# Reordering a weight stream: row units among the early heads, conditioning units among the late ones

## The chip, the cores and the metric

The kernel runs on the eight NeuronCores of one Trainium2 chip. Every core runs the same program on its own share of the tokens and reads all the weights for itself; the cores exchange nothing. The metric is the device time of the slowest core, in microseconds (us). Of three timed runs of the kernel before, the median is 1174.86 us (1161.59 to 1223.01).

## The reference

One decoder layer in float32 (D_MODEL 2048, 8 heads of 128, D_FF 5632), for 256 prompt tokens and 8 sequences of 8 new tokens with 256 cached ones each. Cut to what matters here:

```
mod = silu(c) @ w_ada + b_ada                   # conditioning: shift1, scale1, gate1, shift2, scale2, gate2
u   = x * (1 + scale1) + shift1
q,k,v,f (attention)  q,k,v,g (retention)  gA,gB = split(u @ w_in)
oA = forgetting_attention(q, k, v, log_sigmoid(f));  oB = group_norm(retention(q, k, v)) * silu(g)
merged = sigmoid(gA) * (oA @ w_pa) + sigmoid(gB) * (oB @ w_pb)
x  = LN(ALPHA * x + gate1 * (merged @ w_o))
a, b = split((x * (1 + scale2) + shift2) @ w_up);  x = LN(ALPHA * x + gate2 * ((gelu(conv3(a)) * b) @ w_down))
```

The outputs are x, and the new keys, values, forget logits, retention states and convolution tails.

## The kernel before, in words

**The stream.** All big weights are one tensor `w` of 696 chunks, each 128 x 1024 float32 (512 KB). SyncE issues one DMA for each chunk, in order (`load`, L494 to L502), into 13 buffers `raw` (`RAW`); from the merge on, four more (`MORE`) lie where x was. The load of chunk n waits until TensorE has used chunk n - 13 (`LEAVES`), so the stream runs at most 13 chunks ahead of TensorE.

**The units.** `weave()` (L71) lists the units in stream order. There are four kinds that matter here:
- A conditioning unit (`ada`, 24 of them) is eight chunks, multiplied with `c_silu_of`, two tokens wide. A chunk is two matmuls of 512 columns, each on a strip of 32 columns of the array; four strips take turns.
- A row unit (`qr`, `qa`, `gr`, two each; `ga`, `gb`, four each) is eight chunks, multiplied with `rows`, the core's own 42 tokens. A chunk is two matmuls, each on a half of 64 columns of the array.
- A tile unit (`ka`, `va`, `kr`, `vr` of one head h, `TILES`) is two chunks. ScalarE makes a rounded part `w_hi` of the chunk, VectorE the rest `w_lo`, and TensorE does 24 matmuls of 266 columns over the whole array, since every core needs keys and values of all tokens. The split of a chunk stands `LEAD` = 4 chunks ahead in the orders of ScalarE and VectorE, so that it comes behind the copy of the tile that was finished just before it.
- After the heads come `pa`, `pb`, `o` (the merge), then `a`, `b` and `down` (the feed-forward part).

Around head 0 stand `ada0` to `ada8`, `qr0` and `qa0`. From head 1 on, a list `fill` is woven in: a filled tile unit is one tile chunk, four chunks of a fill unit, the other tile chunk, and the last four of the fill unit. Heads 1 and 2 fill all four tiles (40 chunks a head), heads 3 to 7 the first three (32 chunks). The fill list alternates conditioning and row units. What is left of it comes after head 7: 24 chunks.

**The jobs.** `schedule()` (L107) turns the units into one list `SCHEDULE`, which every engine walks in order. Besides chunks it holds work due so many chunks later: a turn (four transposes, L1239) after each row or conditioning unit, and for each head six jobs (`HEAD_JOBS`), five chunks apart (`HEAD_GAP`), for transposes, scores, retention and attention. Head 0 also has the forget logits (`logits`, 32 matmuls `u,f_hl`, then `logits_turned` and `key_bias`). Its six jobs begin at `head_free`, 12 chunks behind its last tile (L165).

**Before the merge** the first merge unit's sums wait on VectorE for all eight gates (`sig_made`), and POOL's `expand` waits for the last gate and tile chunk.

Of the kernel before, what the change touches and what calls it, by code (L numbers as in the profile page):

```python
# [68 lines left out]
def weave():  # L69

    def whole(kind, index, chunks=8):
        return (kind, index, 0, chunks)

    ada = [whole("ada", g) for g in range(24)]
    half = [[(name, 0, c, 1) for name in TILES] for c in range(2)]
    units = [ada[0], ada[4], ada[1], ada[5], ada[2], *half[0][0:2], ada[6], *half[0][2:4], ada[3], ada[7], ada[8]]  # L80
    units += [*half[1][0:2], whole("qr", 0), *half[1][2:4], whole("qa", 0)]
    rows_units = [whole("qr", 1), whole("qa", 1), whole("gr", 0), whole("gr", 1)]
    rows_units += [whole(kind, g) for kind in ("ga", "gb") for g in range(4)]
    fill = [ada[9]]
    for g in range(10, 23):
        fill += [*rows_units[g - 10:g - 9], ada[g]]
    for h in range(1, H):
        for n, name in enumerate(TILES):
            between = fill.pop(0) if n < 3 or h in (1, 2) else None
            units.append((name, h, 0, 1))  # L90
            if between:
                units.append((*between[0:2], 0, 4))
            units.append((name, h, 1, 1))
            if between:
                units.append((*between[0:2], 4, 4))
    units += fill
    pa, pb = ([whole(name, g, 4) for g in range(4)] for name in ("pa", "pb"))
    units += [*pa[0:2], *pb[0:2], pa[2], pb[2], whole("o", 0), pa[3], pb[3]]
    units += [whole("o", 1), whole("o", 2), whole("o", 3), ada[23]]
    for j in range(NFF):  # L100
        units += [whole("a", j), whole("b", j)]
        if j:
            units.append(whole("down", j - 1))
    return units + [whole("down", NFF - 1)]
# [4 lines left out]
KMAJOR = ("o", "down")  # L109
LAST = {"o": 3, "down": NFF - 1}  # L110
UNITS = weave()
HEAD_JOBS = ["rows", "ret_scores", "scores", "ret_out", "probs_t", "attend"]
HEAD_GAP = 5
# [3 lines left out]
def schedule():  # L117

    out, due, n, head_free = [], [], 0, 0

    def at(chunk, *entry):
        due.append((chunk, len(out) + len(due), entry))

    def emit(limit):
        for item in sorted(due):
            if item[0] <= limit:
                out.append(item[2])
                due.remove(item)

    last_before_merge = [u[:2] for u in UNITS].index(("pa", 0)) - 1  # L130
    for number, (kind, index, first, count) in enumerate(UNITS):
        if (kind, index) in (("pa", 0), ("a", 0)):
            emit(1 << 30)
        for c in range(first, first + count):
            out.append(("chunk", n, kind, index, c))
            n += 1
            if kind in KMAJOR and index == LAST[kind] and c % 2:

                g, norm = c // 2, 0 if kind == "o" else 1
                out.append(("rows_of", kind + "_out", g))  # L140

                end = n + 7 - 2 * g
                at(n + 1 + (g == 2), "turn", kind + "_out", g)
                at(n + 1 + (g == 2), "use", kind + "_out", g)
                if g == 0:
                    at(n + 3, "norm_shift", norm)
                for part in {0: [], 1: [0, 1]}.get(g, [g]):
                    at(n + 2 + (g == 2), "norm_part", norm, part)
                    at(end + 1, "norm_sum", norm, part)
                if g == 3:  # L150
                    for k, stage in enumerate(("norm_mean", "norm_std", "norm_scale", "norm_out")):
                        at(n + 5 + k, stage, norm)
            emit(n)
        unit = (kind, index)
        if kind in TILES:
            if first + count == 2:
                out.append(("tile", *unit))
                if kind == "kr":
                    at(n + 1, "rope", "kr", index)
                if kind == "vr":  # L160
                    if index == 0:
                        at(n + 1, "logits", 0)
                        at(n + 3, "logits_turned", 0)
                        at(n + 6, "key_bias", 0)
                        head_free = n + 12  # L165
                    head_free = max(n + 2, head_free)
                    gap = LAST_GAP if index == H - 1 else HEAD_GAP
                    for job in HEAD_JOBS:
                        at(head_free, job, index)
                        head_free += gap  # L170
                    if index == H - 1:
                        at(head_free - gap - 1, "center", 0)
                        at(head_free - gap + 2, "variance", 0)
                        at(head_free - gap + 4, "ob", 0)
        elif kind not in KMAJOR and first + count == CHUNKS_OF.get(kind, 8):
            out.append(("rows_of", *unit))
            at(n + 2, "turn", *unit)
            at(n + 2, "use", *unit)
            at(n + 3, "use2", *unit)
            at(n + 4, "use3", *unit)  # L180
            if kind == "ada" and 4 <= index < 8:
                at(n + 3, "u_f32", index - 4)
                at(n + 4, "u_parts", index - 4)
                at(n + 5, "u_own", index - 4)
            if unit == ("ada", 23):
                at(n + 5, "expand", 1)
        if number == last_before_merge:
            at(n, "expand", 0)
    emit(1 << 30)
    return out  # L190


SCHEDULE = schedule()
CHUNKS = sum(u[3] for u in UNITS)
MERGE0 = next(e[1] for e in SCHEDULE if e[0] == "chunk" and e[2] == "pa")
# [1346 lines left out]
```

## Time and profile before

| | |
|---|---|
| timed runs, median (lowest to highest) | 1174.86 us (1161.59 to 1223.01) |
| the profiled execution, its own time | 1158.88 us |
| its span on the slowest core (core 1) | 1157.0 us |
| spans of all cores | 1149.4 to 1157.0 us |
| TensorE busy | 941.2 us (81%) |
| DMA queue of SyncE, share of 16 engines | 96.9% |
| bytes moved by the core's DMA engines | 374.32 MB |

The page gives busy time and idle time of each engine, and who ended the idle time. For this kernel two views belong together: the rate of the DMA engines by stretch of time, and the times at which TensorE begins each head, since the stream and TensorE are held together by the 13 buffers: either can wait for the other. A DMA share of 1.00 means that all 16 engines were busy.

### The profile page before, as it was taken

The page shows a single profiled execution, that of the slowest core. Times are in us where ns is not written, and L with a number is a line of the kernel's source. Part 1 is how long each engine was busy: PE and PEld are TensorE (multiplying, and loading weights), DVE is VectorE, ACT ScalarE, POOL GpSimd, SP SyncE. Part 2 cuts the span into 40 slices and gives each one's busy share as a digit, 9 for nine tenths or more (in the row PEclk, how much of TensorE's full clock was granted, in tenths as well). Part 3 has the DMA queues.
Part 4 walks back from the last instruction along what each step waited for, and adds up shares of the span by engine and source line. Part 5 has one row for each costly group of instructions (what it writes and reads, how often), then busy time and mean ns, then how long its engine had stood idle before and what let it go on. Part 6 is the DMA issues. An engine that isn't in the chain of part 4 may idle for free.

```text
span 1157.0 us, 12208 instructions; the slowest of 8 cores (1149.4 to 1157.0 us)
## 1 busy us (share of the span) xinstructions
PE 941.2 (81%) x4926; PEld 413.5 (36%) x4926; DVE 184.0 (16%) x370; ACT 180.8 (16%) x357; POOL 138.2 (12%) x275
## 2 busy tenths in 40 slices
PE   5567769999999999999998778777677767776776
PEld 0115146665666576757652112111111111111112
DVE  0001112222223232333221102000000000000003
ACT  0001122332223232223221001100000000000001
POOL 3110221010101010101022000210011101110111
PEclk7888989999999999999999999999999999999998
DMA  8999999999999999999999999999999999999995
GB/s 261 339 316 337 328 334 316 334 324 327 340 325 331 316 319 313 316 319 296 332 330 333 334 332 336 328 337 332 329 339 326 337 329 331 337 329 334 336 326 204
DMA packets 103976, 374.32 MB, mean 324 GB/s; under 512 B 11938, under 2 KB 13518, under 8 KB 103666
## 3 DMA queue, kind: packets, MB, share of 16 engines
q1 hardware_dynamic: 102802, 370.62, 96.9%
q0 software_dynamic: 1120, 2.93, 1.0%
q8 instruction: 39, 0.64, 0.2%
q14 instruction: 15, 0.12, 0.0%
HBM read 371.67 MB, written 1.84 MB: 323 GB/s over the span
## 4 chain that ended last, share of the span: by engine, by line
DMA 58%; PE 39%; DVE 1%; ACT 1%; issue 0%; SPq 0%; POOL 0%; POOLq 0%; DVEq 0%; ACTq 0%
DMA raw<-in_w 58%; PE bank L1130 37%; PE bank L1239 1%; PE bank L1136 1%; DVE w_lo L889 0%; PE bank L1331 0%; ACT w_hi L727 0%; SPq L502 0%; DVE r L889 0%; DVE added L942 0%; ACT k_swap L727 0%; POOL r L569 0%; POOLq L383 0%; ACT q_swap L727 0%; DVE r L973 0%
## 5 line engine op out<-in xcount | busy, mean ns | idle before, releaser
L1130 PE MATMUL bank<-raw,rows 128*64 128x512 f32 x1152 | 298.5, 612 | 80.1 <-DMA raw<-in_w 78.3
L1130 PE MATMUL bank<-raw,c_silu_of 128*32 128x512 f32 x768 | 161.7, 643 | 45.7 <-DMA raw<-in_w 39.0
L1130 PE MATMUL bank<-u_lo,w_hi 128*128 128x266 f32 x512 | 155.3, 303 | 16.4 <-DVE w_lo L889 16.4
L1130 PEld LDWEIGHTS bank<-raw,rows 128*64 128x64 f32 x1152 | 62.3, 135 | 264.3 <-DMA raw<-in_w 196.6
L1130 PE MATMUL bank<-u_hi,w_lo 128*128 128x266 f32 x512 | 149.6, 292 | 0.0
L1130 PE MATMUL bank<-u_hi,w_hi 128*128 128x266 f32 x512 | 149.4, 292 | 0.0
L727 ACT ACTIVATE row_buf<-bank 128x512 f32<-128x512 f32 x76 | 45.2, 595 | 511.9 <-PE bank L1130 511.9
L1130 PE MATMUL bank<-raw,hidden 128*64 128x512 f32 x352 | 94.7, 616 | 36.2 <-DMA raw<-in_w 35.7
L1130 PEld LDWEIGHTS bank<-u_lo,w_hi 128*128 128x128 f32 x512 | 100.1, 196 | 58.8 <-issue 51.0
L889 DVE TENSOR_TENSOR w_lo<-raw,w_hi 128x1024 fp32r<-128x1024 f32 x64 | 81.9, 1291 | 226.7 <-ACT w_hi L727 226.7
L942 DVE TENSOR_REDUCE added<-bank 128x168 f32<-128x336 f32 x41 | 20.8, 507 | 514.8 <-PE bank L1239 514.8
L1130 PEld LDWEIGHTS bank<-u_hi,w_hi 128*128 128x128 f32 x512 | 100.2, 196 | 0.0
L1130 PEld LDWEIGHTS bank<-u_hi,w_lo 128*128 128x128 f32 x512 | 99.9, 195 | 0.0
L727 ACT ACTIVATE w_hi<-raw 128x1024 fp32r<-128x1024 f32 x64 | 66.8, 1052 | 49.9 <-DMA raw<-in_w 49.7
L1130 PEld LDWEIGHTS bank<-raw,c_silu_of 128*32 128x32 f32 x768 | 25.6, 111 | 127.4 <-DMA raw<-in_w 82.7
L1130 PEld LDWEIGHTS bank<-raw,hidden 128*64 128x64 f32 x352 | 17.8, 134 | 104.6 <-DMA raw<-in_w 88.6
L1130 PE MATMUL bank<-raw,merged 128*64 128x512 f32 x128 | 34.5, 617 | 13.5 <-DMA raw<-in_w 13.5
L1239 PE MATMUL bank<-consts,row_buf 128*128 128x128 f32 x260 | 42.5, 287 | 1.6 <-ACT row_buf L727 1.4
L707 POOL COPY a_ext<-s_conv 128x8 f32<-128x8 f32 x11 | 2.1, 191 | 347.1 <-ACTq L820 347.1
L1239 PEld LDWEIGHTS bank<-consts,row_buf 128*128 128x128 f32 x260 | 28.2, 142 | 39.6 <-issue 32.8
L641 POOL TENSOR_SCALAR probs<-probs,smx 42x522 f32<-42x522 f32 x8 | 12.7, 1592 | 196.3 <-DVE smx L1069 196.3
L584 POOL TENSOR_SCALAR x<-x,mod 128x258 f32<-128x258 f32 (+1 forms) x32 | 14.0, 456 | 80.9 <-DVE mod L889 80.9
(225 smaller groups left out, 504.6 us busy)
## 6 DMA issues: line engine op xcount, KB each, us to landing
raw<-in_w SPq DMA_DIRECT2D x696, 512.0 KB, 18.3
x<-in_x SPq DMA_DIRECT2D x1, 2128.0 KB, 22.9
consts<-in_consts SPq DMA_DIRECT2D x1, 1106.5 KB, 23.4
state<-in_state POOLq DMA_DIRECT2D x1, 512.0 KB, 11.0
out_ret_prompt<-state_p SPq DMA_DIRECT2D x1, 512.0 KB, 14.3
out_ret_sample<-state SPq DMA_DIRECT2D x1, 512.0 KB, 14.2
few<-in_few SPq DMA_DIRECT2D x1, 427.2 KB
out_kv_new<-kv_own SPq DMA_DIRECT2D x1, 336.0 KB, 4.4
```

Source lines behind the costliest of these rows:

```text
L584: nc.gpsimd.tensor_scalar(x[:, k, s:t], x[:, k, s:t], mod[:, KD + k, col:col + 1], mod[:, k, col:col + 1], ALU.mult, ALU.add).then_inc(u_f ...
L641: nc.gpsimd.tensor_scalar(probs[:], probs[:], smx[:, 5:6], None, ALU.mult).then_inc(probs_made, 1)
L707: nc.gpsimd.tensor_copy(a_ext[q][:, :, QP:QP + 2], s_conv[:, k, :]).then_inc(hist, 1)
L727: return nc.scalar.activation(out, in_, ACT.Copy, scale=scale)
L889: return nc.vector.tensor_tensor(out, in0, in1, op)
L942: nc.vector.tensor_reduce(both[:], halves, AX.X, ALU.add).then_inc(turn_is_read(unit), 1)
L1130: return nc.tensor.matmul(out, lhsT, rhs, start=start, stop=stop, skip_group_check=True)
L1136: ins = nc.tensor.transpose(out[0:m, c * P:(c + 1) * P], src[:, c * P:c * P + m], c_("ident"))
L1239: ins = nc.tensor.transpose(TURN[n % 2][:, b * P:(b + 1) * P], block, c_("ident"))
```

## The change

`weave()` gives the same 696 chunks in another order, and the first six jobs of head 0 begin 14 chunks behind its last tile instead of 12. The units `qr0` and `qa0`, which stood between tiles of head 0, join the fill list. Head 1 gets qr0, qa0, qr1 and ada9; head 2 qa1, gr0, gr1 and ada10; head 3 ga0, ga1, ga2 and ada11; head 4 ga3, gb0, ada12 and ada13. Heads 5 to 7 get ada14 to ada22, three each. After head 7 stand gb1, gb2 and gb3, where gb3, ada21 and ada22 stood. Heads 3 and 4 now fill all four tiles too (40 chunks). No instruction is added or taken away.

```diff
-    units += [*half[1][0:2], whole("qr", 0), *half[1][2:4], whole("qa", 0)]
-    rows_units = [whole("qr", 1), whole("qa", 1), whole("gr", 0), whole("gr", 1)]
+    units += half[1]
+    rows_units = [whole(kind, g) for g in range(2) for kind in ("qr", "qa")] + [whole("gr", 0), whole("gr", 1)]
     rows_units += [whole(kind, g) for kind in ("ga", "gb") for g in range(4)]
-    fill = [ada[9]]
-    for g in range(10, 23):
-        fill += [*rows_units[g - 10:g - 9], ada[g]]
+    fill = []
+    for k in range(3):
+        fill += [*rows_units[3 * k:3 * k + 3], ada[9 + k]]
+    fill += [*rows_units[9:11], *ada[12:23], *rows_units[11:]]
     for h in range(1, H):
         for n, name in enumerate(TILES):
-            between = fill.pop(0) if n < 3 or h in (1, 2) else None
+            between = fill.pop(0) if n < 3 or h <= 4 else None
...
-                        head_free = n + 12
+                        head_free = n + 14
```

The first place is TensorE in head 7, between the second chunk of `va` and the first of `kr`; `raw` are weight chunks, `c_silu_of` the conditioning input, `rows` the tokens, and the three rows in the middle are the job of the retention output. Before:

```order
L1130 MATMUL bank<-u_hi,w_lo_69 128x266
L1130 MATMUL bank<-raw_57,rows 64x512 x2
L1130 MATMUL bank<-att,vr_rows 128x42 x3
L1130 MATMUL bank<-q_cross,state 128x42
L1130 MATMUL bank<-vr_rows,kr_rows 128x128 x2
L1130 MATMUL bank<-raw_58,rows 64x512 x2
L1130 MATMUL bank<-raw_59,rows 64x512 x2
L1130 MATMUL bank<-raw_60,rows 64x512 x2
L1130 MATMUL bank<-u_lo,w_hi_75 128x266
```

And with the change:

```order
L1131 MATMUL bank<-u_hi,w_lo_69 128x266
L1131 MATMUL bank<-raw_57,c_silu_of 32x512 x2
L1131 MATMUL bank<-att,vr_rows 128x42 x3
L1131 MATMUL bank<-q_cross,state 128x42
L1131 MATMUL bank<-vr_rows,kr_rows 128x128 x2
L1131 MATMUL bank<-raw_58,c_silu_of 32x512 x2
L1131 MATMUL bank<-raw_59,c_silu_of 32x512 x2
L1131 MATMUL bank<-raw_60,c_silu_of 32x512 x2
L1131 MATMUL bank<-u_lo,w_hi_75 128x266
```

The four chunks of a row unit (gb2) became four of a conditioning unit (ada21); the job stands where it stood.

The second place is ScalarE between the last tiles of head 0 and the first of head 1; `kr`, `vr` and `ka` are copies of finished tiles, `w_hi` the splits, `f_t` and `bias` the forget logits, `row_buf` the first step behind a finished unit. Before:

```order
L727 ACTIVATE k_swap<-bank 64x266 x2
L727 ACTIVATE q_ret<-added_104 128x168
L727 ACTIVATE q_swap<-added_104 64x168 x2
L727 ACTIVATE vr_127<-bank 128x266
L831 ACTIVATE f_t<-f_t 128x24
L833 ACT_TABLE_LOAD
L833 ACTIVATE f_t<-f_t 128x24
L727 ACTIVATE w_hi_75<-raw_54 128x1024
L727 ACTIVATE bias<-bank 8x512
L727 ACTIVATE bias_new<-bank 8x10
L727 ACTIVATE row_buf_111<-bank 128x512
L727 ACTIVATE w_hi_76<-raw_59 128x1024
```

And with the change:

```order
L728 ACTIVATE k_swap<-bank 64x266 x2
L728 ACTIVATE vr_127<-bank 128x266
L728 ACTIVATE w_hi_76<-raw_56 128x1024
L832 ACTIVATE f_t<-f_t 128x24
L834 ACT_TABLE_LOAD
L834 ACTIVATE f_t<-f_t 128x24
L728 ACTIVATE bias<-bank 8x512
L728 ACTIVATE bias_new<-bank 8x10
L728 ACTIVATE ka_122<-bank 128x266
L728 ACTIVATE w_hi_77<-raw_61 128x1024
```

The units qr0 and qa0 are gone from here, so the forget logits of head 0 now stand among the first chunks of head 1, and one split stands ahead of them.

## Rows read from the trace of the kernel before

**Rows 1.** The page: span, rate in 40 slices, and the chain that ended last.

```profile
span 1157.0 us, 12208 instructions; the slowest of 8 cores (1149.4 to 1157.0 us)
...
GB/s 261 339 316 337 328 334 316 334 324 327 340 325 331 316 319 313 316 319 296 332 330 333 334 332 336 328 337 332 329 339 326 337 329 331 337 329 334 336 326 204
...
DMA 58%; PE 39%; DVE 1%; ACT 1%; issue 0%; SPq 0%; POOL 0%; POOLq 0%; DVEq 0%; ACTq 0%
```

**Rows 2.** Windows: stretch, length, busy by engine, PEclk, DMA share, GB/s.

```profile
195.00:257.00 62.00, 62.00 (x395) 37.62 (x394) 15.69 (x31) 18.34 (x36) 6.67 (x11) 1.00 0.99 324
257.00:320.00 63.00, 60.96 (x391) 38.48 (x389) 15.91 (x29) 16.40 (x32) 5.66 (x9) 0.97 1.00 336
320.00:373.00 53.00, 50.95 (x351) 33.92 (x347) 16.37 (x26) 15.25 (x29) 7.69 (x9) 1.00 0.99 328
373.00:428.00 55.00, 55.00 (x361) 36.57 (x359) 15.68 (x28) 15.21 (x29) 7.14 (x8) 1.00 1.00 325
428.00:480.00 52.00, 52.00 (x351) 34.64 (x350) 17.26 (x29) 15.23 (x30) 7.14 (x8) 1.00 0.96 313
480.00:535.00 55.00, 55.00 (x360) 36.57 (x359) 15.68 (x28) 15.01 (x29) 7.14 (x8) 1.00 0.98 317
535.00:587.00 52.00, 52.00 (x351) 34.63 (x350) 16.11 (x28) 14.40 (x29) 6.13 (x8) 1.00 0.97 311
640.00:1140.00 500.00, 363.84 (x1460) 85.50 (x1458) 26.53 (x67) 30.36 (x72) 40.64 (x104) 1.00 1.00 333
```

**Rows 3.** Timeline of TensorE: start, length, what; where heads 1 to 7 begin.

```profile
194.79 0.39 PE L1130 MATMUL bank<-u_lo,w_hi 128*128 128x266 f32 x1
...
257.10 0.39 PE L1130 MATMUL bank<-u_lo,w_hi 128*128 128x266 f32 x1
...
320.44 0.39 PE L1130 MATMUL bank<-u_lo,w_hi 128*128 128x266 f32 x1
...
373.47 0.37 PE L1130 MATMUL bank<-u_lo,w_hi 128*128 128x266 f32 x1
...
427.94 0.37 PE L1130 MATMUL bank<-u_lo,w_hi 128*128 128x266 f32 x1
...
480.36 0.37 PE L1130 MATMUL bank<-u_lo,w_hi 128*128 128x266 f32 x1
...
534.83 0.37 PE L1130 MATMUL bank<-u_lo,w_hi 128*128 128x266 f32 x1
```

**Rows 4.** The same timeline: the end of head 7, and the first merge chunks.

```profile
586.91 0.60 PE L1239 MATMUL bank<-consts,row_buf 128*128 128x128 f32 x4
...
614.95 1.51 PE L1130 MATMUL bank<-raw,oa 128*64 128x512 f32 x6
```

**Rows 5.** Loads issued in 480 to 535 us: time to landing.

```profile
DMA to landing us min/median/max: 4.6/7.1/9.6
```

**Rows 6.** Timeline of TensorE: pieces of fill units, four records a chunk.

```profile
363.13 1.92 PE L1130 MATMUL bank<-raw,c_silu_of 128*32 128x512 f32 x16
...
395.41 1.91 PE L1130 MATMUL bank<-raw,c_silu_of 128*32 128x512 f32 x12
...
410.59 2.79 PE L1130 MATMUL bank<-raw,rows 128*64 128x512 f32 x12
```

**Rows 7.** Timeline of TensorE around head 0: idle time in brackets, and what ended it.

```profile
157.66 3.65 PE L1130 MATMUL bank<-raw,rows 128*64 128x512 f32 x16
162.71 1.08 PE L1130 MATMUL bank<-raw,rows 128*64 128x512 f32 x4 [1.40 <-DMA raw<-in_w]
...
171.49 0.59 PE L1130 MATMUL bank<-u_lo,w_hi 128*128 128x266 f32 x1 [3.39 <-DVE w_lo L889]
...
181.59 0.39 PE L1130 MATMUL bank<-u_lo,f_hl 128*128 128x266 f32 x1 [1.18 <-ACT vr L727]
...
185.73 1.94 PE L1130 MATMUL bank<-raw,rows 128*64 128x512 f32 x8
```

**Rows 8.** Waits of TensorE between 180 and 620 us: total, times, longest.

```profile
PE bank L1130 <- DVE w_lo L889: 4.1, 2, 2.0
```

## The prediction

> **What bounds the kernel now.** I read the page first. The chain that ended last is 58% DMA and 39% TensorE [rows 1], so neither alone sets the time, and the question is in which stretch which one does. The rate in slices says where: from slice 20 on it is about 332 GB/s, in slices 14 to 19 (376 to 549 us) it is 313 to 319 and once 296. The windows make this exact. From 640 to 1140 us all 16 engines are busy and move 333 GB/s, while TensorE is busy for 364 of 500 us [rows 2]. That is the pace of the stream: 0.524 MB / 333 GB/s = 1.575 us a chunk, 50.4 us for a head of 32 chunks and 63.0 us for one of 40. In heads 5, 6 and 7 the share falls to 0.96 to 0.98 and the rate to 311 to 317 [rows 2]. Since everything behind 640 us runs at the stream's pace, each microsecond in which the engines have nothing to fetch there is a microsecond of the kernel, and the loss against 333 GB/s is (5 x 53 + 8 x 55 + 20 x 52 + 16 x 55 + 22 x 52) / 333 = 0.8 + 1.3 + 3.1 + 2.6 + 3.4 = **11.2 us** in heads 3 to 7. Heads 1 and 2 are at 324 and 336, together 1.1 us under pace, which I leave as it is.
>
> Why do the engines run dry? The starts of the heads [rows 3, 4] give TensorE's time for each: 62.3, 63.3, 53.0, 54.5, 52.4, 54.5 and 52.1 us for heads 1 to 7. Against 63.0 and 50.4 it loses 2.6, 4.1, 2.0, 4.1 and 1.7 us in heads 3 to 7, 14.5 us in all. TensorE is the slower of the two there, and the buffers took 14.5 - 11.2 = 3.3 us of it before the stream had to wait. Loads in head 6 land 7.1 us (4.6 at least) after issue [rows 5], out of the 13 x 1.575 = 20.5 us that the buffers reach ahead: TensorE's delay has eaten the rest. So heads of 40 chunks are balanced, heads of 32 are too heavy for TensorE, and after head 7 it has slack: 28.0 us for 24 chunks [rows 4] against 37.8 of the stream.
>
> **The change part by part.** No bytes and no instructions come or go; only the balance by stretch changes.
>
> *A row unit against a conditioning unit.* Heads 4 and 6 hold two row units and one conditioning unit, heads 3, 5 and 7 one and two. 54.5 less the mean of 53.0, 52.4 and 52.1 is 2.0 us a swap. By pieces, three row chunks take 2.79 us and three conditioning chunks 1.91 [rows 6]: 0.88 x 8/3 = 2.3 us. I take 2.1. The upper bound is the piece of four conditioning chunks that no job breaks, 1.92 us [rows 6], against 4/3 x 2.79 = 3.7: 1.8 a half, 3.6 a unit. Most halves are broken by a turn or a job, so I stay at the low end.
> Here a rule of the Trainium skill weighs in. TensorEngine Tiling (Array Packing), Theoretical Speedup, gives up to 2x for a small dimension of at most 64 and up to 4x for at most 32, so a conditioning chunk would cost half a row chunk: 3.7 us a unit, where the heads show 2.0. By the rule the whole loss would come back; by the heads most of it.
>
> *Head 0 and head 1.* I follow the lag of TensorE behind the stream, and call it L0 at the start of head 1 before. At the start of head 2 it was L0 - 0.7 (62.3 against 63.0), at head 3 L0 - 0.4, and the stream ran dry from L0 - 0.4 + 3.3 = L0 + 2.9 on. With the change head 2 begins 16 chunks earlier in the stream, without ada10 and qa1 ahead of it. That is 25.2 us of stream, but only 5.1 (8/3 x 1.91) + 7.4 (8/3 x 2.79) + 1.2 (two turns of 0.60 [rows 4]) = 13.7 us of TensorE. The idle time around qr0 and qa0 goes as well, since TensorE no longer catches up with the stream there: 1.40 + 3.39 + 1.18 us [rows 7], and about 1 us, an estimate, for the smaller waits between the chunks of that unit. So the lag at head 2 is L0 - 0.7 + 25.2 - 13.7 - 7.0 = L0 + 3.8, over the limit by 0.9, and by 1.9 if the small pieces stay away from this sum. I book **1.5 us** lost in head 1. The forget logits (4.1 us [rows 7]) and the two jobs behind them move from head 0 into head 1 and are in this sum on both sides. Behind them on TensorE stand qr0 and the tiles of head 1, on ScalarE the copy of ka and its split; these wait no longer than qa0 did.
>
> *Heads 2 and 3* hold three row units and one conditioning unit in 40 chunks. Head 2 had two and two and took 63.3 us, with one wait of 2.0 us for a split [rows 8] behind a short conditioning half after kr; a row half covers it now. 63.3 - 2.0 + 2.1 = 63.4, so 0.4 lost in each. *Head 4* is what head 2 was, with the wait again: 63.3, 0.3 lost. *Head 5* is head 3 with its row unit swapped: 53.0 - 2.1 = 50.9, 0.5 lost. *Heads 6 and 7*: 52.3 - 2.1 = 50.2, nothing lost. With the buffers' reserve used up in head 1, these 1.6 us cost in full.
>
> *After head 7* TensorE has 24 row chunks instead of 8 and 16: 28.0 + 2 x 2.1 to 3.6 = 32 to 35 us, under the stream's 37.8. Two things are hidden by that slack: the extra work, and the later gb3, whose gate must be ready when the first `pa` sums are used. Were the slack gone, each microsecond over 37.8 would delay loads in the same way. POOL's `expand` waits for the last of these chunks now, and waited for ada22 before, which ended at the same place. The last split wait, the one behind kr, stays twice (before: heads 2 and 3; now 4 and 5).
>
> *Sum.* Loss before 11.2, loss left 1.5 + 1.6 = 3.1, gain **8.1 us**. The profiled execution took 1158.9 us, so one like it takes 1158.9 - 8.1 = **1150.8 us**. With the swap at its upper bound and no loss in head 1 it is 1158.9 - 11.2 = 1147.7; with twice the loss left, 1153.9.
>
> **The rivals.**
>
> *A, as summed: 1150.8 us, chance 0.58.* For it: rate and head times tell the same story from two sides.
>
> *B, no gain: 1159 us, 0.17.* The rate falls not because the buffers are full but because TensorE, ScalarE and VectorE are busy on chunks while they land, or because the cores disturb each other. Then the loss moves with the tiles, and these don't change. Against it: head 2 has TensorE as busy as head 5 and runs at 336 GB/s [rows 2]. For it: head 1 is at 324 without an obvious reason.
>
> *C, slower: 1164 us, 0.12.* The four last tile chunks of head 0 now come back to back, and each needs its split. A split that isn't ready costs TensorE up to 3.4 us [rows 7]; four of them are 13.6 us, which fall where the lag is already at its limit, so they go into the stream in full: 1150.8 + 13.6 = 1164.4. The splits of ScalarE and VectorE stand four chunks ahead, which speaks against it. It decides against the change once TensorE is idle for more than 8.1 us over my count between 150 and 260 us.
>
> *D, everything comes back: 1147.7 us, 0.13.* Consecutive conditioning chunks overlap on the array as in the unbroken piece (1.92 us for four, [rows 6]), and a unit costs 3.6 us less than a row unit. Heads 5 to 7 then take 49 us, TensorE catches up there, and head 1 must stay under its limit too. The rule of TensorEngine Tiling above gives this time as well; that heads 3 to 7 differ by only 2.0 a swap speaks against it.
>
> **How the numbers follow.** These times are of one profiled execution. The timed runs lie above it: the lowest by 2.7 us, the median by 16.0. A measured median of the change would so be between 1153.5 and 1166.8; I give 1159, near the middle. The range goes from 1147, where D holds and a run takes no longer than the profiled one, to 1178, which is C nearly with the median's distance (1164.4 + 16.0 = 1180). It leaves out less than 2 in 10. A change of 2% is 23 us, about what a measurement of this kernel can tell from no change, and no case reaches it: faster by over 2% only by scatter of the medians, 0.06, slower 0.03, within 0.91. Against the kernel before on the same chip I expect a ratio of 0.993.
>
> **What would show it.** In the profile of the changed kernel: the rate in the last three heads at 330 GB/s or more with a DMA share of 1.00, head 5 at about 51 us and heads 6 and 7 at about 50; heads 2 and 3 at about 63.4; less idle time of TensorE around 160 to 195 us; the first merge chunk at about 607 us instead of 615.0 [rows 4]; from there on the same 333 GB/s. B is right if the late heads still run under 320 GB/s although their loads land later after issue than 7 us. C is right if TensorE waits for `w_lo` in heads 0 and 1. The sum is wrong in a term if head 1 shows a rate far under 324, for then the reserve ran out much earlier than I count.

## The result: 0.7% faster, with the balance that was forecast and smaller terms

| | before | changed |
|---|---|---|
| median of 34 runs each | 1159.98 us (1157.92 to 1223.01) | 1153.93 us (1151.59 to 1210.29) |
| profiled execution | 1158.88 us | 1154.83 us |
| slowest core's span | 1157.0 us | 1152.4 us |
| first merge chunk on TensorE, mean of the cores | 612.3 us | 607.5 us |

The ratio of comparable runs is **0.9934**, with a 95% interval of 0.9915 to 0.9954: some 7.6 us by the ratio, 6.05 us by the two medians. The two profiled executions lie 4.05 us apart. Below, "loss" is one number from each trace: the landing of chunk 360's load (the first merge chunk) less the landing of chunk 96's, as a mean over the eight cores, minus 264 times the same run's own pace. The pace is taken from the landings of chunks 400 to 690, behind the heads. Before, the pace is 1.583 us a chunk and the loss 8.8 us; with the change they are 1.587 and **2.1 us**. The measure is good to about 1 us: with the pace of before, the changed kernel's loss would be 3.1.

The page of the changed kernel: span, rate in 40 slices, and the shares of the chain that ended last.

```profile
span 1152.4 us, 12210 instructions; the slowest of 8 cores (1145.6 to 1152.4 us)
...
GB/s 262 336 325 334 332 330 316 317 329 311 326 324 341 326 329 336 328 338 327 316 344 325 327 342 327 337 334 330 334 331 330 335 327 334 333 323 342 328 329 198
...
DMA 57%; PE 40%; DVE 1%; SPq 1%; ACT 1%; issue 0%; POOL 0%; POOLq 0%; DVEq 0%; ACTq 0%
```

Slices 14 to 19, which moved 313 to 319 GB/s and once 296 [rows 1], now move 326 to 338; only slice 20, the end of head 7, is at 316. What else is low lies between 173 and 288 us, slices 7, 8 and 10 with 316, 317 and 311, in heads 1 and 2. The windows by head on core 3 (columns as in rows 2: stretch, length, busy of TensorE, its weight loads, VectorE, ScalarE and POOL, granted clock, DMA share, GB/s) say the same:

```profile
164.00:233.00 69.00, 69.00 (x438) 43.22 (x436) 17.22 (x35) 21.32 (x42) 9.84 (x19) 1.00 0.98 316
233.00:296.00 63.00, 63.00 (x397) 38.56 (x395) 17.16 (x30) 17.28 (x36) 6.21 (x10) 1.00 0.96 319
296.00:359.00 63.00, 62.68 (x397) 38.08 (x389) 19.00 (x33) 16.18 (x32) 5.14 (x8) 1.00 1.00 331
359.00:423.00 64.00, 61.96 (x398) 38.58 (x390) 17.81 (x34) 15.93 (x31) 5.12 (x8) 0.97 1.01 333
423.00:475.00 52.00, 49.95 (x352) 34.93 (x353) 13.75 (x27) 15.00 (x27) 7.16 (x8) 0.97 1.00 328
475.00:525.00 50.00, 50.00 (x350) 33.58 (x349) 13.90 (x27) 14.56 (x28) 7.14 (x8) 1.00 1.01 330
525.00:576.00 51.00, 50.44 (x354) 33.98 (x353) 12.41 (x26) 13.94 (x27) 6.35 (x8) 1.00 1.00 325
640.00:1140.00 500.00, 366.62 (x1464) 87.56 (x1463) 27.23 (x70) 32.85 (x77) 40.64 (x104) 0.99 1.00 332
```

In the last three heads before the change the DMA share was 0.96 to 0.98 [rows 2]; here it is 1.00 and 1.01. Only heads 1 and 2 are under 1.00, and there the rate is 316 and 319. Against 332 that is 69 x 16 / 332 + 63 x 13 / 332 = 3.3 + 2.5 us on this core. It is the slowest core and has the lowest rate in head 1. In the same windows the eight cores have 316 to 327 in head 1 (mean 322.6) and 318 to 324 in head 2 (mean 320.6), against a mean of 329.9 from 640 to 1140 us: 1.5 + 1.8 us. Before the change the window from 164 to 233 us was also under pace, 327.6 against 332.8 as means, which is 1.1 us. Loads issued between 475 and 525 us, the answer to rows 5:

```profile
DMA to landing us min/median/max: 10.2/12.8/16.7
```

They are issued 12.8 us before they land instead of 7.1 [rows 5]: TensorE gives its buffers back earlier than it did. TensorE's timeline, columns as in rows 3, at the starts of heads 1, 2 and 3, the end of head 7 and the first merge chunk:

```profile
164.01 0.28 PE L1131 MATMUL bank<-u_lo,w_hi 128*128 128x266 f32 x1
...
233.00 0.39 PE L1131 MATMUL bank<-u_lo,w_hi 128*128 128x266 f32 x1
...
296.55 0.36 PE L1131 MATMUL bank<-u_lo,w_hi 128*128 128x266 f32 x1
...
576.34 0.60 PE L1240 MATMUL bank<-consts,row_buf 128*128 128x128 f32 x4
...
610.45 0.65 PE L1131 MATMUL bank<-raw,oa 128*64 128x512 f32 x2
```

and its waits for splits between 180 and 620 us (total, times, longest):

```profile
PE bank L1131 <- DVE w_lo L890: 5.0, 4, 2.0
```

### The profile page after: what moved, and what is told of

It is laid out like the page before. It is cut to its first block, busy times and chain, and to the rows that moved or that the text cites. A ratio compares the mean times of both kernels' runs of the same rounds, so it can differ in the third digit from the quotient of the medians.

```text
span 1152.4 us, 12210 instructions; the slowest of 8 cores (1145.6 to 1152.4 us)
## 1 busy us (share of the span) xinstructions
PE 942.4 (82%) x4926; PEld 416.0 (36%) x4926; DVE 184.1 (16%) x370; ACT 184.0 (16%) x359; POOL 134.5 (12%) x275
## 4 chain that ended last, share of the span: by engine, by line
DMA 57%; PE 40%; DVE 1%; SPq 1%; ACT 1%; issue 0%; POOL 0%; POOLq 0%; DVEq 0%; ACTq 0%
DMA raw<-in_w 57%; PE bank L1131 37%; PE bank L1240 1%; PE bank L1137 1%; SPq L503 1%; DVE w_lo L890 1%; ACT w_hi L728 1%; PE bank L1332 0%; ACT k_swap L728 0%; DVE r L890 0%; POOL r L570 0%; DVE added L943 0%; POOLq L384 0%; DVE gated L890 0%; DVE r L974 0%
## 5 line engine op out<-in xcount | busy, mean ns | idle before, releaser
L1131 PE MATMUL bank<-raw,c_silu_of 128*32 128x512 f32 x768 | 158.5, 631 | 48.6 <-DMA raw<-in_w 41.8
L1131 PE MATMUL bank<-u_lo,w_hi 128*128 128x266 f32 x512 | 155.8, 304 | 14.4 <-DVE w_lo L890 14.4
## 6 DMA issues: line engine op xcount, KB each, us to landing
state<-in_state POOLq DMA_DIRECT2D x1, 512.0 KB, 11.2
out_ret_prompt<-state_p SPq DMA_DIRECT2D x1, 512.0 KB, 14.4
```

Of the source, the lines that this page charges most:

```text
L1131: return nc.tensor.matmul(out, lhsT, rhs, start=start, stop=stop, skip_group_check=True)
```

## Two explanations, and what the chips can tell apart

**T1**, the forecast's own: in heads 3 to 7 TensorE is slower than the stream, its delay fills the 13 buffers, and from then on each microsecond that TensorE is late is one that the stream stands still. **T2**, its rival B: the rate falls because the engines are busy on tile chunks, or the cores disturb each other; TensorE's lateness is a mere companion. The runs below are on two other chips (e1 to e4 on one, e5 to e12 on the other), each beside timed runs of the kernel before on the same chip. One thing about them has to be said first, since it sizes every number: on these chips the undisturbed stream is slower, 1.602 to 1.606 us a chunk in e1 to e8 and 1.598 to 1.601 in e9 to e12, where the two profiles of the first chip had 1.583 and 1.587. The expectations of the first four runs still count with 1.575 us, so with more of a shortfall of TensorE than there is there.

### TensorE relieved: run e1

The kernel before, without the `u_lo` matmul in the tiles of heads 3 to 7. A third of the work on those tiles is left out, and nothing else is changed: same stream, same splits, same jobs.

```diff
-                        mm(out, hi[:, w], u_lo[:, k, :], start=k == 0)
-                        mm(out, hi[:, w], u_hi[:, k, :])
+                        full = index < 3
+                        if full:
+                            mm(out, hi[:, w], u_lo[:, k, :], start=k == 0)
+                        mm(out, hi[:, w], u_hi[:, k, :], start=k == 0 and not full)
```

> The kernel before, without the u_lo x w_hi matmuls of the tiles in heads 3 to 7 (8 a chunk; these tiles lose their low part). The stream and its order are unchanged. Theory T1 (the stream stops because TensorE holds all 13 buffers): each of these heads loses 64 matmuls of 0.124 us, 7.9 us, and falls from 52 to 54 us to 45 to 50, under the stream's 50.4; the rate goes to 333 GB/s there and the kernel gains the whole loss of 11.2 us, ratio 0.990. Theory T2 (the rate falls by itself while engines work on landing chunks, or by the other cores): rate 311 to 317 stays, gain 0 to 2 us, ratio 0.998 to 1.000.

Measured: 1167.28 us beside 1171.97, ratio 0.9963 (0.9950 to 0.9976). The windows of heads 4 to 7 and of the stretch behind them, core 1 of this kernel:

```profile
373.00:428.00 55.00, 52.06 (x330) 31.66 (x330) 16.69 (x31) 16.04 (x32) 4.26 (x8) 1.00 1.00 327
428.00:480.00 52.00, 45.64 (x277) 29.32 (x273) 14.71 (x28) 14.73 (x29) 4.27 (x8) 0.93 1.00 327
480.00:535.00 55.00, 50.52 (x311) 29.25 (x311) 17.15 (x30) 16.87 (x33) 4.26 (x8) 1.00 1.00 327
535.00:587.00 52.00, 47.62 (x288) 27.76 (x290) 13.86 (x32) 13.54 (x29) 4.27 (x8) 0.97 1.00 324
640.00:1140.00 500.00, 364.71 (x1445) 86.57 (x1443) 26.16 (x66) 29.76 (x71) 40.64 (x104) 0.99 1.00 328
```

The same stretches of the kernel before on the other of the two chips, at the same pace (run e5, core 7; heads 5, 6 and 7, and behind them):

```profile
428.00:480.00 52.00, 52.00 (x352) 34.63 (x352) 17.25 (x29) 15.25 (x30) 7.14 (x8) 1.00 0.99 323
480.00:535.00 55.00, 55.00 (x360) 36.57 (x359) 15.68 (x28) 15.01 (x29) 7.14 (x8) 1.00 0.98 316
535.00:587.00 52.00, 52.00 (x351) 34.63 (x351) 16.09 (x28) 14.42 (x29) 6.13 (x8) 1.00 0.97 311
640.00:1140.00 500.00, 359.27 (x1430) 84.98 (x1430) 25.16 (x64) 29.76 (x71) 40.65 (x104) 0.99 1.00 328
```

With TensorE relieved, 323, 316 and 311 GB/s become 327, 327 and 324, against an undisturbed 328. VectorE and ScalarE are about as busy in both, and the eight cores stream as before. The loads of the sixth head, first of e1, then of e5:

```profile
DMA to landing us min/median/max: 14.0/16.2/18.0
```

```profile
DMA to landing us min/median/max: 5.5/8.1/10.0
```

The loss falls from 4.8 us (e5) to 1.4. That the recovered time is only 4 us and not the 11 of the forecast goes with the slower stream: there is less for TensorE to be behind. The run leaves one form of T2 open, that TensorE's own work on the tiles slows the stream, since that work is what it takes away. Against this form stand the changed kernel's last three heads: TensorE is as busy there (50.00 of 50.00 us in the sixth) and the stream runs at 325 to 330.

### Each part of the change alone: runs e2 and e3

e2 is the kernel before with the fill list reordered as in the change but with qr0 and qa0 left in head 0, and heads 3 and 4 at 32 chunks. e3 takes only qr0 and qa0 out of head 0 and moves its first jobs back.

```diff
-    fill = [ada[9]]
-    for g in range(10, 23):
-        fill += [*rows_units[g - 10:g - 9], ada[g]]
+    fill = [*rows_units[0:3], ada[9], *rows_units[3:6], ada[10], rows_units[6], *ada[11:13]]
+    fill += [rows_units[7], *ada[13:15], rows_units[8], *ada[15:23], *rows_units[9:]]
```

> The kernel before with the order of the fill list alone: row units early (three in heads 1 and 2, one in heads 3 to 5, none in 6 and 7), gb1 to gb3 after head 7; qr0 and qa0 stay in head 0, heads 3 and 4 keep 32 chunks. T1: heads 3 to 5 take 52.4 to 53, heads 6 and 7 50.6; they lose 6.9 us against the stream instead of 14.5, heads 1 and 2 add 2 x 2.1 less the 2.0 wait of head 2. Loss left 5 to 6 of 11.2 us: 5 to 6 us faster, ratio 0.995. T2: no change, 1.000.

```diff
-    units += [*half[1][0:2], whole("qr", 0), *half[1][2:4], whole("qa", 0)]
+    units += half[1]
...
-    fill = [ada[9]]
+    fill = [whole("qr", 0), whole("qa", 0), ada[9]]
...
-                        head_free = n + 12
+                        head_free = n + 14
```

> The kernel before with the other part alone: qr0 and qa0 leave head 0 and open the fill list, first jobs 14 chunks behind; the list still alternates, heads 3 to 7 keep 32 chunks with the old mixture, and 40 chunks stand after head 7. T1: heads 3 to 7 lose their 14.5 us as before, and the reserve of 3.3 us is used up in head 1 (three row units, the forget logits): the loss grows from 11.2 to about 15.7, 3 to 5 us slower, ratio 1.003 to 1.004. T2: no change. If it is the removal of the idle time around qr0 and qa0 that pays, it is 5 to 6 us faster.

Measured: e2 1170.91 us, ratio 1.0005 (0.9980 to 1.0030); e3 1173.98 us, ratio 1.0004 (0.9992 to 1.0016). The losses are 4.1 and 6.7 us, beside 4.8 of the kernel before (e5) and 8.8 of it on the first chip; one profile each. In e2 TensorE takes 53.9, 52.6, 52.6, 50.6 and 50.6 us for heads 3 to 7, where before it took 53.6, 54.5, 52.4, 54.5 and 52.2 (e5), 6.9 us less in all, and yet the landings give back only 0.7. Split at the end of head 2 they say where it went: in chunks 176 to 336 (heads 3 to 7) e2 loses 2.2 us where e5 loses 4.3, but in chunks 96 to 176 (heads 1 and 2, now with three row units each) it loses 1.6 where e5 loses nothing, and TensorE takes 63.5 and 62.9 us for them instead of 62.3 and 62.4. Besides, heads 6 and 7 are under this chip's pace of 51.3 us for 32 chunks, where a faster TensorE gains nothing. In e3 head 1 grows to 69.1 us and heads 4 to 7 stay at 54.5, 52.4, 54.5 and 52.2, so nothing is won. Neither part changes the time by anything that can be measured here: both forecasts of T1 (0.995 and 1.003 to 1.004) missed, and 1.000 is what T2 gave for both. These two runs don't speak for T1. Both parts together do shorten the time (e6, below), by 3.9 us. That fits the idea that the two units from head 0 are what lets heads 3 and 4 hold 40 chunks and so carry row units at the stream's pace, but no run varied that alone.

### Fewer buffers: runs e4 and e12

If the buffers are full, taking two away must cost about two chunks' time in the kernel before, and less in the changed one.

```diff
-RAW = 13
+RAW = 11
```

> The kernel before with RAW = 11 weight buffers instead of 13. T1: the stream has to wait 2 chunks earlier, 2 x 1.575 = 3.15 us less reserve, and all of it is lost in heads 3 to 7: 3 us slower, ratio 1.0027. T2: no change, since 11 chunks in flight keep the engines busy anyway.

> The changed kernel with 11 weight buffers instead of 13. The kernel before lost 6 us by that. T1: the changed kernel is at the edge of the reserve in heads 1 to 3 and has no heavy heads behind them, so it loses less, 2 to 4 us against the changed kernel: ratio to before 0.999 to 1.001. If the change had removed the dependence on the buffers altogether, 0 us, ratio 0.997; if it only moved the heavy stretch, 6 us, ratio 1.002.

Measured: in the kernel before 1178.23 us, ratio **1.0053** (1.0039 to 1.0066), 6.2 us slower, loss 10.1 us. In the changed kernel 1168.34 us, ratio 0.9976 (0.9950 to 1.0003) to the kernel before with 13 buffers: about 1 us behind the changed kernel, within the noise. The windows of heads 5 and 7 and of the rest in e4, core 6:

```profile
428.00:480.00 52.00, 52.00 (x351) 34.64 (x351) 15.90 (x29) 15.34 (x30) 5.78 (x8) 1.00 0.97 310
...
535.00:587.00 52.00, 52.00 (x351) 34.63 (x351) 15.87 (x29) 14.63 (x29) 5.76 (x8) 1.00 0.97 310
...
640.00:1140.00 500.00, 356.72 (x1428) 84.82 (x1430) 25.25 (x64) 29.82 (x72) 40.61 (x104) 1.00 1.00 327
```

TensorE is busy for the same time as in e5 (52.00 of 52.00 us) and the undisturbed rate is the same within 1 GB/s, but the stream falls behind earlier: head 5 is at 310 instead of 323 (means of the cores 313 and 323), head 7 at 310 and 311. T2 forecast no change. The landings show where the rest goes: in chunks 96 to 176 (heads 1 and 2) e4 loses 2.9 us where e5 loses nothing, and in chunks 176 to 336 it loses 7.0 where e5 loses 4.3. For the changed kernel landings and time don't say the same. The loss with 11 buffers is 5.7 us beside 3.3 with 13 (e6), 2.4 more, which is within the forecast of 2 to 4; the time shows only the 1 us. Both times were off my count of 3 us, in different directions, so the reserve of the buffers isn't the single threshold that I took it for. A reading that fits, and that no run here tests: TensorE's delay swings inside a head (tile chunks, then light ones, then a job), and each peak over the reserve costs.

### The change again, and the change with TensorE relieved: runs e5, e6 and e7

e5 and e6 are the two kernels as they are. e7 is the changed kernel without the `u_lo` matmul in the tiles of heads 1 to 7 (the diff of e1 with `full = index < 1`).

> The kernel before once more, for its trace on the chip of this call. On the chip of the first four runs the stream's plain pace was 1.605 us a chunk (328 GB/s) where the first two profiles had 1.583 to 1.587. T1 says that the loss in heads 1 to 7 depends on it: about 9 us at 1.585, about 5 us at 1.605, since a slower stream is easier for TensorE to follow. T2 expects the same loss at either pace.

> The changed kernel on the same chip as the run before it. T1: loss left 2 us at a pace of 1.585 (ratio 0.993 to before), about 1 us at 1.605 (ratio 0.996 to 0.997, since the kernel before loses only 5 there). T2: ratio 0.993 whatever the pace.

> The changed kernel, without the u_lo x w_hi matmuls of the tiles in heads 1 to 7 (those tiles lose their low part). T1: TensorE is under the stream's pace in all heads, so the loss left goes: 1 to 2 us faster than the changed kernel, and its rate in heads 1 to 7 equals the plain one. This is the most that any order of these units can give. If more than 4 us come back, TensorE costs the stream more than the full buffers explain.

Measured: e5 1170.34 us in one run (18 runs of the same kernel on this chip have the median 1172.55); e6 1168.61 us, ratio **0.9967** (0.9954 to 0.9979); e7 1166.85 us, ratio 0.9961 (0.9946 to 0.9976). Losses 4.8, 3.3 and 2.1. So the gain is about half of what it was on the first chip (the intervals just touch), as T1 forecast for the slower stream and T2 did not. The loss falls by only 1.5 us of the 3.9, though, and T1 had it at about 1 in e6. e7 estimates what is left for any order of this work: 1.8 us by the medians, 0.7 by the ratios, whose intervals overlap. It also shows that not all of a loss is TensorE's work on the tiles: with that relieved in heads 1 to 7, 2.1 us are left, as much as the changed kernel had on the first chip. Heads 1 and 2, a late stretch and the rest of the changed kernel on this chip (e6, core 3):

```profile
165.00:234.00 69.00, 69.00 (x436) 43.22 (x435) 17.22 (x35) 21.49 (x43) 9.12 (x18) 1.00 1.00 329
234.00:298.00 64.00, 64.00 (x401) 39.05 (x400) 18.31 (x33) 17.32 (x36) 6.20 (x10) 1.00 0.98 319
...
525.00:576.00 51.00, 50.44 (x354) 33.98 (x353) 13.10 (x27) 13.97 (x27) 6.29 (x11) 1.00 1.00 326
640.00:1140.00 500.00, 360.60 (x1434) 85.31 (x1434) 24.92 (x63) 30.52 (x71) 40.65 (x104) 0.99 1.00 328
```

Head 1 is at 329 on this core, but core 3 is no measure for it: the eight cores have 311 to 332 there (mean 322.6) and 317 to 328 in head 2 (mean 321.8), against 328.6 behind the heads. So both heads still run about 2% under pace, as on the first chip.

### Unbroken conditioning pieces: runs e8 and e11

Rival D said that a conditioning unit could cost much less if nothing breaks its four-chunk pieces. In e8 the turn of a unit and the jobs of a head are moved to where they fall between pieces.

```diff
-                        head_free = n + 14
-                    head_free = max(n + 2, head_free)
+                        head_free = n + 16
+                    head_free = max(n + (5 if index <= 4 else 1 if index < H - 1 else 2), head_free)
...
-            at(n + 2, "turn", *unit)
+            at(n + 1, "turn", *unit)
```

> The changed kernel with the turns one chunk earlier (right behind the first tile chunk) and the six jobs of each head due right behind a tile chunk, so that no piece of four conditioning chunks is broken: 1.92 us for four instead of 2.8 to 2.9. T1: heads 1 to 3 take 65, 63 and 61.5 us instead of 69.0, 63.5 and 62.9, the loss left goes, 1 to 2 us faster than the changed kernel; new waits for w_lo of 1 to 2 us behind the shorter pieces cost nothing while TensorE is under the pace. Rival: these waits (and lower clock after them) take back what the pieces save, no change.

Measured: 1174.26 us, ratio **1.0046** (1.0014 to 1.0079), and loss 5.0: slower than the change by 5.6 us by the medians and 9 by the ratios. The waits of TensorE between 140 and 620 us in e6 (core 3), then in e8 (core 4), are what differs:

```profile
PE bank L1131 <- DVE w_lo L890: 10.1, 7, 2.6
```

```profile
PE bank L1131 <- DVE w_lo L890: 38.0, 29, 3.6
```

One of the 29, in TensorE's timeline of e8:

```profile
500.97 1.93 PE L1131 MATMUL bank<-raw,c_silu_of 128*32 128x512 f32 x16
504.76 0.40 PE L1131 MATMUL bank<-u_lo,w_hi 128*128 128x266 f32 x1 [1.86 <-DVE w_lo L890]
```

The piece is as short as promised, four chunks in 1.93 us, and TensorE then stands still for 1.86 us for the split of the next tile's first chunk. On ScalarE of the same kernel the order is the tile's copy out of the bank first, the split behind it:

```profile
509.86 0.40 ACT L728 ACTIVATE va<-bank 128x266 f32<-128x266 f32 x1
510.13 1.07 ACT L728 ACTIVATE w_hi<-raw 128x1024 fp32r<-128x1024 f32 x1
```

The copy waits for the tile's last matmul, so the split comes ready a certain time behind it. A piece that a turn or a job breaks can cover more of that time than the short one. That this order is what makes the waits is argued here, not shown: with broken pieces there are 7 of them, with unbroken ones 29, and over the eight cores they come to 11.3 and 37.6 us. The Trainium skill, TensorEngine Tiling (Array Packing), Theoretical Speedup, is borne out on the piece itself: 1.93 us against the 3.72 of four 64-column chunks (4/3 x 2.79 [rows 6]) is close to its two times between a dimension of 32 and one of 64. The run as a whole didn't gain from it.

If the split is what fails, it has to start earlier. `LEAD` is the number of chunks that a split stands ahead of its use; e11 is e8 with one more.

```diff
-LEAD = 4
+LEAD = 5
```

> The run with turns and jobs behind tile chunks, now with LEAD = 5. If its loss came from the splits that stand behind the tile copies (29 waits for w_lo, 38 us on its slowest core), the waits go and heads 5 to 7 fall from 57.5, 53.2 and 52.9 to the stream's 51.4: 5 to 6 us faster than that run, ratio to before 0.996. If the jobs' new places cost by their own handoffs, it stays at 1.003 to 1.005.

Measured: 1172.51 us, ratio 0.9998 (0.9958 to 1.0038), w_lo waits 31.3 us in 19 (core 5), loss 3.6. By the ratio more than half of what e8 lost against the change comes back, but the intervals of the two overlap. Most of the waits stay, so the place behind the copy can't be their only cause. Yet in the profile TensorE's heads 5 and 6 fall from 57.4 and 53.2 us to 54.9 and 51.5, near the 54.8 and 50.8 of e6, and it reaches the first merge chunk at 613.0 us (620.3 in e8, 613.4 in e6). The profiled execution took 1166.8 us where the median is 1172.5: the comparable runs of e8 spread from 1170.9 to 1186.8 us and those of e11 from 1164.9 to 1176.1, and what makes them do so stays open.

### Splits one chunk earlier: runs e9 and e10

The same line alone, in the kernel before (e9) and in the changed one (e10).

> The kernel before with LEAD = 5: the split of a tile chunk stands one chunk earlier in the orders of ScalarE and VectorE, ahead of the copy of the finished tile, and no longer waits for it. T1: the two waits of 2 us behind kr in heads 2 and 3 go, TensorE is 4 us less behind when the heavy heads come, and about 3 us of the loss come back: ratio 0.997 at a pace near 1.605, with heads 2 and 3 at 61 and 51 us. Rival: the earlier split delays the tile copies and with them POOL's rope and the jobs, no change.

> The changed kernel with LEAD = 5. T1: the waits behind kr in heads 4 and 5 go (two of 2 us), but the stream has all its pace there already, so at most 1 us against the changed kernel: ratio to before 0.996 to 0.997 at a pace near 1.605. It is no repair of a loss but takes away what could become one.

Measured: e9 1167.73 us, ratio 0.9979 (0.9953 to 1.0005), no change that is clear of noise; e10 1166.02 us, ratio **0.9955** (0.9928 to 0.9982). The waits in e9 between 180 and 620 us:

```profile
PE bank L1130 <- DVE w_lo L889: 1.5, 1, 1.5
```

In the kernel before, head 2 falls from 62.4 to 60.4 us on TensorE and head 3 from 53.6 to 52.2 (e5 to e9). e10 has the lowest ratio of all, but its interval overlaps that of the changed kernel on this chip (0.9954 to 0.9979). Whether it beats the changed kernel isn't settled. The losses of the one profile each are 2.5 us (e9) and 4.4 (e10), beside 4.8 and 3.3 without the earlier split, so in e10 loss and time point different ways.

## Why the prediction was right, and where its sizes were off

**The mechanism.** The late heads came back to the stream's rate with a DMA share of 1.00, and loads there are issued earlier. The forecast's sign for B, late heads under 320 GB/s, didn't appear. What decides against B are this profile together with e1, which leaves the stream alone, and e4, which leaves TensorE alone. TensorE's times in the kernel before fit too: heads 4 to 6 take 54.5, 52.4 and 54.5 us on every core of the first profile, and the same in e5 and in e4, at another pace of the stream and with fewer buffers, so there it is TensorE that sets the time. That C is wrong the changed kernel's profile shows. Waits of TensorE between 100 and 260 us, core 3, and the second of them in the timeline:

```profile
PE bank L1131 <- DVE w_lo L890: 6.2, 2, 3.6
```

```profile
150.29 0.59 PE L1131 MATMUL bank<-u_lo,w_hi 128*128 128x266 f32 x1 [2.60 <-DVE w_lo L890]
```

The second stands ahead of the first of the four tile chunks that now come back to back; behind it, up to the end of head 1, there is none, where rival C had up to four. Over the whole run its waits for w_lo come to 14.4 us, and to 16.4 before. D didn't happen: heads 5 to 7 take about 51 us, not 49, and e8 shows that forcing it costs more than it brings.

**The times of the heads**, mean of the cores where they differ:

| | forecast | measured |
|---|---|---|
| heads 2, 3, 4 | 63.4, 63.4, 63.3 | 63.5, 62.9, 62.8 |
| heads 5, 6, 7 | 50.9, 50.2, 50.2 | 51.8, 50.9, 50.8 |
| after head 7 | 32 to 35 | 34.0 |
| first merge chunk, slowest core | about 607, from 615.0 | 610.5, from 615.0 |
| first merge chunk, mean of the cores | | 607.5, from 612.3 |

The first merge chunk was forecast 8 us earlier, and comes 4.5 us earlier on the slowest cores (core 1 before, core 3 with the change) and 4.8 in the mean.

The swap of a row unit for a conditioning one was priced at 2.1 us. That was measured between heads with two row units and heads with one; the change swaps the last one too, from 52.3 us (the heads with one) to 50.9 and 50.8 in heads 6 and 7, so **1.5 us**. The failed step is that I took one price for both swaps. How much the second is worth is not quite clear: 50.9 is close to the stream's 50.8 us for 32 chunks, and TensorE, once it is level with the stream, can't be faster. Where the stream is slower (e2) heads 6 and 7 took 50.6, which makes it 1.7. It cost nothing in the end. Head 5 differs between the cores, 50.3 to 55.6 us.

**The terms of the sum.** The loss before was booked at 11.2 us, from one core and one pace of 333 GB/s (its terms give 11.3 unrounded). By the landings the cores lose 7.4 to 11.8 us, and the core taken has the most; their mean is 8.8 us: mis-sized by 2.4. The loss left was booked at 3.1 and is 2.1. The gain of 8.1 thus became 6.7 by the landings, each at its own pace. The profiled execution gained less: it took 1154.83 us where 1150.8 was forecast, a gain of 4.05 and so half of the 8.1. The forecast had the stream keep the same 333 GB/s behind the heads, and there it ran at 329.9 (means of the cores; 332.8 before). That slower pace is worth 1.0 us in chunks 96 to 360 and 1.3 behind them. Chunk 96 also landed 1.2 us later than before. Where the loss left lies is only partly as booked: head 1, booked at 1.5, is 1.5 us under pace in the mean, but 1.1 of that was there in the same stretch before; core 3, at 316, is the furthest under the 324 that was named as the sign of a reserve that runs out early. Head 2, booked at 0.4, loses 1.8, and heads 3 to 5, booked at 1.2 together, lose next to nothing. The ratio puts the gain at 7.6 us (5.3 to 9.9 by its interval), and the 0.993 that I gave stands beside 0.9934. That they meet so closely is partly luck: medians and profiles give 6.05 and 4.05 us.

**From the profiled execution to the median.** This was the largest miss in microseconds. Three runs of before had a median 16.0 us over its profiled execution, and I set the change's median halfway, 8 us over 1150.8. Over 34 runs the median of before lies 1.1 us above its profiled execution, and that of the change 0.9 us under its own. 1150.8 with nothing added is 3.1 us under the measured 1153.93; the 1159 that I gave is 5.1 over. The wide range held it either way. That 1159 came out only 5.1 us off is partly luck as well: the profiled execution was 4.0 us slower than forecast, the median lay 9.1 us nearer to its profiled execution than assumed, and the two errors have opposite signs.

## What to carry to other kernels

Where a stream and an engine take turns as the bound, the shares of the whole run say nothing: compare the rate of each stretch with the undisturbed rate of the same run, and the time from issue to landing with the reach of the buffers. Work that only has to be done by the end is then worth moving from stretches in which the engine is late to those in which it isn't, and the most that can bring is found by relieving the engine alone (e1, e7) before any reordering. Such a gain is the difference of two nearly equal paces, so it changes with the stream's pace: 0.9934 on one chip and 0.9967 on another here. And such a difference has to be read on all the cores: one core's rate in one stretch was 316 where the mean was 323.

## What the runs showed of the hardware that I had not expected

The pace of the undisturbed stream, all eight cores at once with a DMA share of 0.99 or 1.00, is not the same everywhere. From the landings it is 1.583 and 1.587 us a chunk in the two profiles of the first chip, 1.604 to 1.606 in the four of the second and 1.598 to 1.606 in the eight of the third. In GB/s from 640 to 1140 us, as means of the cores, that is 333 and 330, and 328 to 330 on the others, so two profiles on one chip can lie as far apart as two chips. From 1.583 to 1.604 it is 14.6 us over 696 chunks, about the 12 by which the same code is slower there (1171.97 and 1172.55 us beside 1159.98). The Trainium skill, HBM Reference, Specifications (TRN2), gives about 358 GB/s as the share of a core when both cores of a pair stream. No stretch of a head's length here came nearer to it than 337 (the changed kernel, core 4, 359 to 423 us).
